# Rotary embedding of a two-layer trunk: the sine product on VectorE in place of GpSimd

### What is the reference?

```python
def _apply_rope(x, cos, sin):
    ...
    x1, x2 = xf[..., :half], xf[..., half:]
    return jnp.concatenate([x1 * c - x2 * s, x2 * c + x1 * s], axis=-1).astype(x.dtype)

def reference(...):
    cos, sin = _rope_tables(s, HEAD_DIM)
    for l in range(DEPTH):
        h = _rms_norm(x, pre_norm_g[l])
        proj = jnp.einsum('bsd,de->bse', h, w_in[l])
        ...
        ya = _rglru_branch(...)
        yb = _ssd_branch(...)
        yc = _swa_branch(qc, kc, vc, gc, swa_sinks[l], cos, sin)
        yd = _diff_branch(qd, kd, vd, gd, ..., lam_init, cos, sin)
        ys = jnp.stack([ya, yb, yc, yd], axis=2)
        yproj = jnp.einsum('bsnw,nwd->bsnd', ys, w_branch[l])
        gates = jax.nn.sigmoid((merge + b_merge[l]).astype(jnp.float32)).astype(x.dtype)
        merged = jnp.sum(gates.reshape(bsz, s, N_BRANCH, d) * yproj, axis=2)
        out = jnp.einsum('bsd,de->bse', merged, w_out[l])
        x = x + _rms_norm(out, post_norm_g[l])
```

### What was edited?

The product of `rswap` with the sines, 128x1024 float32, is issued by VectorE directly in front of its sum, behind the same wait for the four transfers. GpSimd's `rope` is gone. GpSimd's `rotated_lo`, which for qd writes to a part of T, gets a wait for eight earlier sums `m_acc` of its own layer.

```diff
--- before.py
+++ after.py
@@ -1986,6 +1986,8 @@
                 def rotated(p):
                     if p > 0 and PANELS[p - 1][0] in ROTATED:
                         n = rope_index(p - 1)
+                        dve.wait_ge(s["rope_dma"], at("rope_dma", 64 * (n + 1), layer))
+                        tt(rswap, rswap, sinT.unsqueeze(1).to_broadcast([P, 2, S]), ALU.mult).then_inc(s["rope_sin"], 1)
                         dve.wait_ge(s["rope_sin"], at("rope_sin", n + 1, layer))
                         tt(rcos, rcos, rswap, ALU.add).then_inc(s["rope_done"], 1)
 
@@ -2122,19 +2124,13 @@
                 def tt(o, a, b, op):
                     return pool.tensor_tensor(o, a, b, op)
 
-                def rope(p):
-                    n = rope_index(p)
-                    if n == 0:
-                        pool.wait_ge(s["tables_in"], 16)
-                    pool.wait_ge(s["rope_dma"], at("rope_dma", 64 * (n + 1), layer))
-                    tt(rswap, rswap, sinT.unsqueeze(1).to_broadcast([P, 2, S]), ALU.mult).then_inc(s["rope_sin"], 1)
-
                 def rotated_lo(p):
 
                     kind, i = PANELS[p][0:2]
                     n = rope_index(p)
                     pool.wait_ge(s["rope_hi"], at("rope_hi", 2 * n + 2, layer))
                     if kind == "qd":
+                        pool.wait_ge(s["m_acc"], at("m_acc", 8, layer))
                         pool.wait_ge(s["rope_stack"], at("rope_stack", stacked_after(n - 1), layer))
                     hi = {"kc": kC, "qd": qD[i % 2], "kd": kD[i % 2]}[kind]
                     for t in range(2):
@@ -2175,7 +2171,6 @@
                         pool.wait_ge(s["pool_chain"], at("pool_chain", q + 1, layer))
                         tt(xw, xdt, head(dend[:, c, hs]), ALU.mult).then_inc(s["ssd_x"], 1)
                     if p > 0 and PANELS[p - 1][0] in ROTATED:
-                        rope(p - 1)
                         if PANELS[p - 1][0] != "qc":
                             rotated_lo(p - 1)
                     if p in SCAN_SLOT:
```

### What does the profiler show before the change?

How to read it: one execution, slowest core, us unless ns; L and a number is a source line. 1 busy time by engine, 2 the same in 40 slices (tenths; PEclk the granted TensorE clock), 3 DMA queues, 4 the chain that set the end, 5 groups by cost and what they waited for, 6 DMA issues and landing times. The chain is left out here.

```text
span 1886.7 us, 29241 instructions
## 1 busy us (share of the span) xinstructions
PE 1850.2 (98%) x11480; PEld 1036.3 (55%) x11480; DVE 1283.7 (68%) x1667; ACT 1045.9 (55%) x2012; POOL 367.1 (19%) x240
## 2 busy tenths in 40 slices
PE   7999999999999999999999999999999999999998
PEld 4446765444565565556454466554446555555663
DVE  6777556778737777567567865657876468875763
ACT  5784454456435766555368645544564356765541
POOL 0322021211312332110003230111122232321100
PEclk9999999999999999999999999999999999999999
DMA  6225334367434555444324352344674355554441
GB/s 194 90 89 158 100 107 140 101 157 168 134 107 137 153 148 144 118 135 134 118 68 134 89 164 85 105 148 115 144 182 123 111 149 133 138 140 114 157 145 45
DMA packets 316402, 241.55 MB, mean 128 GB/s; under 512 B 138512, under 2 KB 303338, under 8 KB 316266
## 3 DMA queue, kind: packets, MB, share of 16 engines
q1 hardware_dynamic: 316266, 239.69, 44.3%
HBM read 187.15 MB, written 4.26 MB: 101 GB/s over the span
## 5 line engine op out<-in xcount | busy, mean ns | idle before, releaser
L719 PE MATMUL PS<-hT,wsp 128*128 128x512 f16 (+3 forms) x4680 | 992.5, 370 | 10.4 <-DVE wsp L1624 9.3
L719 PEld LDWEIGHTS PS<-hT,wsp 128*128 128x128 f16 x4680 | 449.5, 98 | 512.6 <-DVE wsp L1624 12.6
L1624 DVE SCALAR_TENSOR_TENSOR wsp<-stage,wsp 128x2048 f16<-128x2048 f32 (+2 forms) x184 | 357.1, 1945 | 72.1 <-ACT wsp L1191 49.7
L719 PE MATMUL PS<-ys,wsp 128*128 128x512 f16 x1536 | 341.4, 379 | 0.0
L1191 ACT ACTIVATE wsp<-stage 128x2048 f16<-128x2048 f32 x124 | 235.7, 1900 | 20.0 <-PE PS L719 16.9
L719 PEld LDWEIGHTS PS<-ys,wsp 128*128 128x128 f16 x1536 | 149.2, 98 | 173.6 <-issue 3.4
L719 PE MATMUL PS<-wsp,hT 128*128 128x256 f16 x1728 | 193.2, 273 | 0.0
L719 PEld LDWEIGHTS PS<-wsp,hT 128*128 128x128 f16 x1728 | 168.5, 98 | 22.8 <-issue 2.3
L2123 POOL TENSOR_TENSOR X<-X,K 128x1024 f32<-128x1024 f32 x26 | 62.9, 2418 | 413.6 <-DMA X<-X 413.6
L1280 ACT ACTIVATE X<-PS 128x512 f32<-128x512 f32 (+1 forms) x88 | 50.7, 592 | 124.1 <-PE PS L719 92.9
L1627 DVE TENSOR_TENSOR Y<-Y 128x512 f32<-128x512 f32 (+6 forms) x106 | 77.0, 751 | 55.6 <-ACT Y L1341 35.6
(11 more groups left out here) (214 smaller groups left out, 2254.0 us busy)
## 6 DMA issues: line engine op xcount, KB each, us to landing
stage<-w_in SPq DMA_DIRECT2D x120, 1024.0 KB, 5.3
stage<-w_branch SPq DMA_DIRECT2D x32, 1024.0 KB, 5.4
X<-X SPq DMA_DIRECT2D x120, 128.0 KB, 2.4
X<-w_out SPq DMA_DIRECT2D x8, 1024.0 KB, 5.4
xres<-x SPq DMA_DIRECT2D x8, 512.0 KB, 5.8
Y<-sums SPq DMA_DIRECT2D x8, 512.0 KB, 5.9
M<-sums SPq DMA_DIRECT2D x8, 512.0 KB, 5.9
Y<-T SPq DMA_DIRECT2D x32, 128.0 KB, 2.6
```

The lines of the kernel that those rows point to most:

```text
L719: return pe.matmul(o, a, b, start=start, stop=stop, skip_group_check=True)
L1624: return dve.scalar_tensor_tensor(out=o, in0=a, scalar=c, in1=b, op0=op0, op1=op1)
```

### What were the times without the change?

| | |
|---|---|
| median of 3 runs | 1883.92 us |
| the profiled execution, its own time | 1888.52 us |
| its span in the profile | 1886.7 us |
| TensorE (PE) busy | 1850.2 us, 98% |
| its weight loads (PEld) | 1036.3 us, 55% |
| VectorE (DVE) busy | 1283.7 us, 68% |
| ScalarE (ACT) busy | 1045.9 us, 55% |
| GpSimd (POOL) busy | 367.1 us, 19%, 240 instructions |
| granted TensorE clock | 0.998 of full speed |

### Faster or slower?

Run time went down by 0.82%.

The changed kernel takes 1871.7 us (median of 4 runs, 1871.56 to 1872.98), the kernel before on the same chip 1886.11 us (4 runs, 1883.33 to 1889.95). The ratio is 0.9918, 95% interval 0.9901 to 0.9936: 0.8% faster, where at most 3 us were forecast.

A forecast was written before the change was run, and what follows sets the result against it. The prediction took TensorE, busy 98%, as the bound. VectorE's 15 us gained and 15 us lost cancel, a stall of about 2 us goes, little reaches the end: gain 0 to 3 us, 1,882.5 us, range 1,877 to 1,888.

The forecast's parts named there:

- TensorE sets the pace, and VectorE's extra work shows only if it makes the low halves of the weights late.: TensorE is busy 98% of the span; its listed wait for VectorE's low halves is 9.3 us in the whole run.
- the 68% of VectorE: VectorE's busy share before the change, onto which 26 products of 1.23 us, 32 us, were to come.
- 14 sums 1.1 us sooner, 12 sums 1.23 us later; that cancels.: VectorE's sums of rotated panels: 14 that waited for GpSimd's product gain 15 us, the other 12 lose 15 us.
- The stall of about 2 us goes with the product.: In attention slots, a 128x256 VectorE scaling starting with GpSimd's product takes 2.51 us; the change removes about 2 us.
- Little reaches the end; the stretch of 110 us holds only 1.78 us of TensorE idle.: Where differential attention's first rotated panels pass, rotated heads are used a slot or more later; expected gain 0 to 3 us.

### Why was the prediction wrong?

**The main cause.** GpSimd's 26 sine products cost VectorE more time than VectorE needs to do them itself. VectorE waited 43.3 us for their results where it now waits 8.4 us for the transfers, 34.9 us less. Its own unchanged instructions are 36.3 us shorter: 23.6 us of that had lain beside 12 of the products, and most of the rest beside the remainders that GpSimd forms behind them. That is 71 us given back for 31.7 us of new work, and VectorE delivers the weight splits and attention results that TensorE runs on. Runs put both halves at about the same size: with unused products on GpSimd in place of the old ones, which nothing waits for, and none on VectorE, the kernel took 1879.6 us beside 1888.1 us of before, and without the product on either engine 1871.6 us. The changed kernel takes 1871.7 us. So the wait was worth 8.5 us, the presence of the work on GpSimd 8.0 us, and the product on VectorE costs 0.1 us. The sum of 16.4 us stands against 14.4 us measured, as the kernel before took 1886.1 us beside the changed kernel and 1888.1 to 1888.7 us beside these runs.

**"TensorE sets the pace, and VectorE's extra work shows only if it makes the low halves of the weights late."** The first part held: without the 26 products on VectorE the time was the same, 1871.6 for 1871.7 us. The path was too narrow. Of the 11.6 us of idle that TensorE lost, 4.8 us were waits for low halves; 2.9 us were waits for GpSimd's own scaling of the attention's output, which stands behind its other work, and 2.1 us for ScalarE's exponentials of the sliding-window attention. The slack isn't a property of the 68% of VectorE either: with GpSimd busy with unused products of about the size of the old ones, the same 26 products raised the time from 1879.6 to 1910.2 us.

**"14 sums 1.1 us sooner, 12 sums 1.23 us later; that cancels."** The first half held: 34.9 us less waiting against 14 products of 1.22 us is 17.8 us, where 15 us were expected. The error was to set the 12 others against it as 15 us of loss. They are the ones in which GpSimd's product ran beside VectorE's own instructions and lengthened them by 23.6 us, so with 14.6 us for the new products VectorE gained 9.0 us there.

**"The stall of about 2 us goes with the product."** This is the term of the sum that was mis-sized. The mechanism was read from the right row, a scaling of 128x256 in 2.51 us that now takes 0.35 us, but it entered the sum once, as 2 us: it came to 23.6 us beside 12 products, and with what lay beside GpSimd's other instructions to 36.3 us over the run. VectorE's balance isn't zero but 34.9 + 36.3 - 31.7 = 39.5 us in its favour. That something held VectorE up was to be seen before the change: 16 differences of 128x256 into float16 had a mean of 1262 ns, longer than those of 128x1024 (1223 ns); they now take 417 ns, 13.5 us less in all. But the timeline has these beside GpSimd's remainders and not beside its sine product: seven of them took 2.35 us, each begun 0.07 to 0.08 us behind a remainder. In the three kernels without work in the product's place (the changed one, the one with GpSimd's wait put back, the one without the product on either engine) none of the 16 is lengthened. Why they no longer meet the remainders is open: both engines' times shifted, and no run moved the remainders alone.

The Trainium skill, SBUF — State Buffer, section "SBUF: two separate sides", states the rule behind it: VectorE and GpSimd share one pair of ports, taken "for the whole instruction" as a lock, by whichever starts first. The trace agrees: the scaling lasted 2.51 us, as long as the product that started with it (2.36 us) and then some, and in the changed kernel with unused products of 128x512 on GpSimd these took 2.07 us by their median and 1.26 us at their shortest, so each engine held up the other. By the same section a VectorE instruction takes part if it runs in a mode that uses both ports, or if it has two inputs in SBUF while GpSimd's reads SBUF. That fits: VectorE's instructions that read PSUM kept their times, those of 128x512 out of G and PSUM into T took 683 ns each before and after.

**"Little reaches the end; the stretch of 110 us holds only 1.78 us of TensorE idle."** This failed, for that stretch stood for all. Over the run the span less TensorE's busy time was 36.5 us and fell by 11.6 us. The largest piece lies around the first rotated query panel of the second layer, where VectorE's four sums and the split took 8.8 us beside GpSimd's product and copies and take 3.8 us now, and TensorE waited 2.84 us.

**A cause not in the prediction: the order on GpSimd.** GpSimd's three copies of the sliding-window attention's values, shifted by one tile, stood behind the product and its wait for a transfer, and so met VectorE's splits. With the wait alone put back into the changed kernel it took 1875.1 us; with the copies alone moved ahead in the kernel before that took 1882.5 us for 1888.1. This is 3.4 to 5.6 us of the gain, within the sum above.

**The remainder: TensorE's clock.** Its busy time fell by 3.9 us for the same instructions. The windows around two waits of the kernel before (start:end, length, busy us of each engine, clock, DMA) show why:

```profile
1040.00:1050.00 10.00, 8.23 (x30) 3.19 (x31) 9.93 (x9) 7.21 (x10) 6.20 (x4) 0.83 0.35 107
1306.00:1316.00 10.00, 7.16 (x26) 2.86 (x26) 8.77 (x7) 3.85 (x4) 3.31 (x2) 0.83 0.16 28
```

A granted clock of 0.83 over 10 us is 3.4 us at the lower level, 1.2 GHz in place of 2.4, or 1.7 us lost in each, 3.4 us together. Both follow TensorE waits, of 2.27 us at 1041.8 us and of 2.84 us. In the changed kernel the same windows of its own time have 1.00:

```profile
1036.00:1046.00 10.00, 7.89 (x36) 3.29 (x37) 9.93 (x9) 8.45 (x12) 5.87 (x4) 1.00 0.34 107
1296.00:1306.00 10.00, 10.00 (x48) 4.57 (x47) 8.74 (x9) 4.74 (x5) 0.00 (x0) 1.00 0.30 89
```

The second is explained, as the wait is gone. The first isn't: the changed kernel still waits 2.24 us at that place, between the layers, and the clock stays up. It fell there in four of the eight kernels profiled, so part of the 1.7 us of the first may be chance, and single executions of the kernel before differ by more than that (1883.33 to 1889.95 us). Nor is the clock the main term: three executions of the kernel before that have a mean granted clock of 1.0 took 1884.97, 1886.13 and 1888.20 us.

What stays open: the 8.5 us for the wait and the 8.0 us for the work aren't independent. While VectorE stands waiting it can't be held up, and the kernel without the wait had 58 us of stall where that of before had some 38 (1283.7 for 1245.7 us busy). The wait can't be had without GpSimd's work in this kernel, so the reverse order of the two steps wasn't tried.

### What carries over to other kernels?

Before costing a move between GpSimd and VectorE, look for VectorE groups whose mean is far above that of larger ones, or whose maximum is that of a GpSimd instruction. For each, find in the timeline which GpSimd instruction ran beside it: the excess beside the one that moves goes with it, and that beside the others may stay, go or come. Then add the waits for its results; only the sum says what the offloaded work costs. A wait at the head of an in-order queue also moves whatever stands behind it, so check where that work lands.

### What was not expected of the hardware?

- Work on both engines at once cost more than its length: with 52 unused products of 1.26 us, 66 us, added to the changed kernel, GpSimd was busy 96 us longer (405.2 for 308.9 us), VectorE 66 us (1345.2 for 1279.1), and the kernel took 38.5 us more.
- Less than 0.1 us stood between being held up and not. In the kernel before, a VectorE difference of 128x256 that began 0.08 us behind GpSimd's remainder (599.00 behind 598.92 us) took 2.35 us and the remainder 2.14 us; in the changed kernel the same one began 0.02 us behind it (595.84 behind 595.82 us) and took 0.42 us, the remainder 2.42 us.
- In the kernel before, half-clock spells of 3.4 us stood right behind TensorE waits of 2.27 and 2.84 us. Not each such wait has one: the wait of 2.2 to 2.3 us between the layers was followed by one in some kernels and by none in others.
